# Modulation vectors of layers 1 and 2 computed in other stages of a three-layer kernel

## The edit

The first long convolution (aconv) computes the shift of layer 1 for the context vector alone, where it computed it for both vectors. The latent vector's shift of layer 1 moves to the first output stage (aout), its gate from there to the second convolution (bconv), and the shift of layer 2 from there to the second heads (bhead), which now compute eight chunks (shift and scale of layer 2), one for each head, in place of four, one for every two heads. So beside two of a head's four weight tiles there are four modulation tiles each in place of two.

```diff
-MODS = [("mod0", 4, 1), ("aconv", 4, 1), ("ahead", 4, 1), ("aout", 4, 1), ("bconv", 4, 1), ("bhead", 4, 1),
+MODS = [("mod0", 4, 1), ("aconv", 4, 1), ("ahead", 4, 1), ("aout", 4, 1), ("bconv", 4, 1), ("bhead", 8, 1),
         ("bout", 4, 1)]
...
-MOD_OF = {"mod0": ((0, 1), 32), "aconv": ((2, 3), 0), "ahead": ((2, 3), 16), "aout": ((2,), 32),
-          "bconv": ((4,), 0), "bhead": ((4,), 16), "bout": ((4,), 32)}
+MOD_OF = {"mod0": ((0, 1), 32), "aconv": ((3,), 0), "ahead": ((2, 3), 16), "aout": ((2,), 0),
+          "bconv": ((2,), 32), "bhead": ((4,), 0), "bout": ((4,), 32)}
...
                     if c + "head" in CHUNK0:
-                        mods(c + "head", i, range(MOD_TILES // 2), MOD_TILES // 2)
+                        per = MOD_TILES // 2 if c == "a" else MOD_TILES
+                        mods(c + "head", i, range(per), per)
...
-                step(0, attn=False)
-                step(1, norm=False, norm2=False, half=1)
-                step(2, norm2=False, chunk=1)
-                step(3, chunk=1, half=1)
-                loop(pe, 2, N_HEADS // 2, two_steps)
-                step(N_HEADS, proj=False, chunk=N_HEADS // 2)
+                if c == "a":
+                    step(0, attn=False)
+                    step(1, norm=False, norm2=False, half=1)
+                    step(2, norm2=False, chunk=1)
+                    step(3, chunk=1, half=1)
+                    loop(pe, 2, N_HEADS // 2, two_steps)
+                    step(N_HEADS, proj=False, chunk=N_HEADS // 2)
+                else:
+                    step(0, attn=False, norm=False, half=1)
+                    step(1, norm=False, norm2=False, chunk=1, half=1)
+                    step(2, norm2=False, chunk=2, half=1)
+                    loop(pe, 3, N_HEADS, lambda i: step(i, chunk=i, half=1))
+                    step(N_HEADS, proj=False, chunk=N_HEADS)
...
                         if proj and phase in CHUNK0 and p in (1, 2):
-                            mod_tiles(phase, chunk, (4 * half + 2 * p - 2, 4 * half + 2 * p - 1))
+                            mod_tiles(phase, chunk, (4 * half + 2 * p - 2, 4 * half + 2 * p - 1) if c == "a" else
+                                      range(4 * p - 4, 4 * p))
...
-                else:
+                elif c == "a":
                     step(0, attn=False, norm=False)
                     step(1, norm=False, half=1)
                     loop(dve, 1, N_HEADS // 2, two_steps)
+                    step(N_HEADS, proj=False)
+                else:
+                    step(0, attn=False, norm=False, half=1)
+                    step(1, norm=False, chunk=1, half=1)
+                    loop(dve, 2, N_HEADS, lambda i: step(i, chunk=i, half=1))
                     step(N_HEADS, proj=False)
```

## The computation

```python
sh_l, sc_l, g_l = jnp.split(jax.nn.silu(c) @ w_mod[l] + b_mod[l], 3, axis=-1)
sh_c, sc_c, g_c = jnp.split(jax.nn.silu(c_ctx) @ w_mod[l] + b_mod[l], 3, axis=-1)
hl = xl * (1.0 + sc_l[:, None, :]) + sh_l[:, None, :]
hc = xc * (1.0 + sc_c) + sh_c
# projection, short convolution, attention in 8 heads, pooling, output projection
xl_new = _layernorm(DEEPNORM_ALPHA * xl + g_l[:, None, :] * out_l, ln_g[l], ln_b[l])
...
# second block, layer 2
shift, scale, gate = jnp.split(c_act @ w_ada[l] + b_ada[l], 3, axis=-1)
h = x * (1.0 + scale) + shift
```

## Baseline

| what | value |
|---|---|
| time, median of 3 runs | 3694.35 us (3692.41 to 3698.99) |
| the profiled execution's own time | 3697.44 us |
| its span | 3695.9 us |
| PE (TensorE) busy | 3438.7 us, 93% |
| DVE (VectorE) busy | 2290.7 us, 62% |
| ACT (ScalarE) busy | 1303.5 us, 35% |
| modulation products on DVE (`scalar_tensor_tensor`, x568) | 412.2 us, 750 ns each |
| `w_lo` on DVE (x296) | 677.5 us, 2290 ns each |
| loads of modulation tiles by GpSimd's queue (x216, 512 KB) | median 4.6 us from issue to landing |
| TensorE clock granted, mean | 0.964 of full speed |

### One profiled run, no edit

The page is one execution under the profiler, slowest core; times in us unless marked ns, Lnnn a source line. Parts: engine busy times, 40 slices in busy tenths (PEclk is TensorE's granted clock), DMA queues, the critical chain, the costliest instruction groups (busy, mean ns, idle before and its releaser), DMA issues.

```text
span 3695.9 us, 48538 instructions
## 1 busy us (share of the span) xinstructions
PE 3438.7 (93%) x16800; PEld 2716.5 (74%) x16800; DVE 2290.7 (62%) x2909; ACT 1303.5 (35%) x1730; POOL 209.9 (6%) x396
## 2 busy tenths in 40 slices
PE   8699998899999999998799999999998988998996
PEld 2299988678767777788688777777875777787784
DVE  5455655787676775656555576765655888544433
ACT  0044543432333433225522344433226212344323
POOL 1000000000000000110000000000110000000000
PEclk9889999999999999998899999999999999999998
DMA  9944445445222222563455232321652222221231
GB/s 359 291 151 177 159 154 213 151 170 197 106 103 100 105 97 72 215 215 138 177 197 180 105 113 107 107 95 72 220 189 91 91 79 91 76 78 63 104 115 65
DMA packets 95164, 516.32 MB, mean 140 GB/s; under 512 B 11536, under 2 KB 11568, under 8 KB 55760
## 3 DMA queue, kind: packets, MB, share of 16 engines
q1 hardware_dynamic: 51328, 343.95, 25.6%
q0 software_dynamic: 43728, 170.91, 13.6%
HBM read 492.80 MB, written 22.02 MB: 139 GB/s over the span
## 4 chain that ended last, share of the span: by engine, by line
PE 64%; DVE 14%; issue 7%; DVEq 6%; DMA 4%; ACT 4%; ACTq 1%; POOL 0%; SPq 0%; POOLq 0%; PEldq 0%
PE acc L990 18%; PE acc L991 18%; PE acc L992 18%; DVE xy L1860 5%; PE pv L1070 2%; DVE w_lo L1367 2%; DVE gates L1414 2%; DVEq L1859 2%; PE S L1051 2%; PE S L1229 2%; DVEq L1403 1%; DMA xy<-in_wm 1%; ACT w_hi L540 1%; PE misc L1211 1%; PE S L1059 1%
## 5 line engine op out<-in xcount | busy, mean ns | idle before, releaser
L990 PE MATMUL acc<-h_hi,w_hi 128*128 128x512 f32 (+1 forms) x4736 | 1757.0, 371 | 146.9 <-DVE h_lo L1373 68.5
L991 PE MATMUL acc<-h_lo,w_hi 128*128 128x512 f32 (+1 forms) x4736 | 1715.3, 362 | 0.0
L992 PE MATMUL acc<-h_hi,w_lo 128*128 128x512 f32 (+1 forms) x4736 | 1714.2, 362 | 0.0
L990 PEld LDWEIGHTS acc<-h_hi,w_hi 128*128 128x128 f32 x4736 | 911.2, 192 | 340.8 <-issue 127.3
L992 PEld LDWEIGHTS acc<-h_hi,w_lo 128*128 128x128 f32 x4736 | 911.3, 192 | 135.8
L991 PEld LDWEIGHTS acc<-h_lo,w_hi 128*128 128x128 f32 x4736 | 912.9, 193 | 130.7 <-issue 6.5
L1367 DVE TENSOR_TENSOR w_lo<-raw,w_hi 128x2048 fp32r<-128x2048 f32 x296 | 677.5, 2290 | 394.9 <-ACT w_hi L540 389.0
L540 ACT ACTIVATE w_hi<-raw 128x2048 fp32r<-128x2048 f32 x296 | 564.8, 1908 | 6.7 <-DVEq L1358 6.2
L540 ACT ACTIVATE ev<-acc 128x512 f32<-128x512 f32 (+1 forms) x210 | 110.8, 532 | 1014.5 <-PE acc L992 980.6
L1414 DVE SCALAR_TENSOR_TENSOR gates<-gates,csil 128x512 f32<-128x512 f32 x568 | 412.2, 750 | 85.2 <-DMA gates<-in_wm 49.7
L540 ACT ACTIVATE work<-S,small 128x768 f32<-128x768 f32 (+1 forms) x160 | 129.0, 812 | 278.3 <-DVE small L1512 278.2
(11 more groups left out here) (202 smaller groups left out, 2146.3 us busy)
## 6 DMA issues: line engine op xcount, KB each, us to landing
raw<-in_w SPq DMA_DIRECT2D x296, 1024.0 KB, 4.8
gates<-in_wm POOLq DMA_DIRECT2D x216, 512.0 KB, 4.6
xy<-in_wm SPq DMA_DIRECT2D x32, 1024.0 KB, 10.6
x_d<-xy POOLq DMA_DIRECT2D x2, 4096.0 KB, 13.9
vtok<-in_wm POOLq DMA_DIRECT2D x8, 512.0 KB, 7.3
qb<-x_d POOLq DMA_DIRECT2D x16, 256.0 KB, 3.3
kb<-x_d POOLq DMA_DIRECT2D x16, 256.0 KB, 4.0
out_y<-xy POOLq DMA_DIRECT2D x4, 1024.0 KB, 4.1
```

The costliest lines, as they stand in the source:

```text
L990: mm(o, w_hi[:, w], h_hi[:, x], start=n == 0, stop=False)
L991: mm(o, w_hi[:, w], h_lo[:, x], start=False, stop=False)
L992: last = mm(o, w_lo[:, w], h_hi[:, x], start=False, stop=n == len(ks) - 1)
```

## Measured

Change in run time: +1.9%.

The changed kernel takes 3765.07 us (median, 3762.50 to 3766.65), the kernel before 3696.05 us beside it: a ratio of 1.0187, with a 95% interval from 1.0169 to 1.0204. It is 69 us slower.

A forecast was written before the change was run, and what follows sets the result against it. The prediction took TensorE, 93% busy, to set the pace in most stages, VectorE mattering only where its queue runs late. From 3694 us, minus 9 (first convolution), plus 76 (second heads), plus 2 (column reductions): 3763 us, range 3728 to 3785.

The forecast's parts named there:

- the direction and the cause: Whole kernel: slower, chance 0.94, as VectorE's added products and transfer waits delay TensorE in the second heads.
- There was no slack on VectorE in the second heads: Second heads: TensorE waits only 1.6 us for VectorE's map, against 18.1 us in the first heads, so almost no slack.
- The waits for the third and fourth tile: Second heads: with 4.6 us to landing, these tiles are used up at about 8.4 and 10.1 us, against 3.25 us.
- The sum for the second heads: Second heads: 11.7 us per head over about 6.5 heads, 76 us, plus 2 us for column reductions.
- the added column sums: Second heads: four more column reductions on TensorE cost 2 us.
- the count of the heads: Second heads: about 6.5 heads count, as head 0 has no attention beside it and head 1 no norm.
- The 11.7 us of a head: Second heads: delay per head from two groups of products, 6.7 + 5 us after slack.
- the slack: Second heads: the first delay meets 0.3 us of slack, the second perhaps 2 us.
- The gain in the first convolution: First convolution of layer 1: 9 us come back of the 12.9 us TensorE waited for w_lo.
- the growing wait: First convolution of layer 1: single-vector tiles outrun their transfers, as in the second convolution with 35.0 us of waits.

## Afterwards

### Why the prediction was right, and which of its terms were off

The prediction said 3763 us and the kernel took 3765 us; the direction and the cause were right. That the number came within 2 us is luck: the gain was taken as 9 us and was 16 to 18, the cost was taken as 78 us and was 89, and the two misses cancel.

**The main cause.** The kernel is 69 us slower because the second heads take 89 us more (548.5 us against 459.2), and the first convolution of layer 1 gives back only 16 to 18. In the second heads, beside each of two weight tiles of a head, VectorE has the products of four modulation tiles in place of two, with two slots for them. The third and the fourth tile are asked for only when the first and second have been used, and VectorE waits for them in the middle of its queue, ahead of the `w_lo`, the maxima and the softmax map that TensorE's next transposes need. With the products kept and the added loads left out, the stage took 492.9 us and the kernel 3707.2 us: 56 us of the 89 are waits for these transfers, and 34 us the products with four added column sums on TensorE. With the loads kept and TensorE's waits filled with unused products, so that its granted clock stood at 1.00 in place of 0.93, the stage still took 544.2 us: the clock is not the main cause.

**There was no slack on VectorE in the second heads: right.** The prediction took it from TensorE's waits for the map: 1.6 us in the second heads, 18.1 us in the first heads with twice the products per weight tile. With the added products but no added loads, the second heads took 492.9 us, close to the first heads' 482 to 485 us. Where one stage of a kernel already has the load that the other is to get, it is the best row to read.

**The waits for the third and fourth tile: right, somewhat too large each.** The prediction took 4.6 us from issue to landing, the median over the kernel, and expected a group of products to grow from 3.25 to 10.1 us. The group took 9.7 us: the third tile was used 3.4 us after its issue, the fourth 4.4 us after. The median of the loads in this stage was 3.7 us:

```profile
gates<-in_wm POOLq DMA_DIRECT2D x64, 512.0 KB, 3.7
```

The Trainium skill, "DMA: Bandwidth & Descriptors", section "Anatomy of one DMA — SWDGE (gpsimd) path", fits a load from this queue as 2.0 us and its bytes at 436 GB/s. For 512 KB that gives 3.2 us, an estimate. The trace comes near it for the third tile (3.4 us); the fourth, issued 1.7 us behind it, took 4.4 us.

**The sum for the second heads: too small, 78 us against 89.** The prediction gave each head 11.7 us and took 6.5 heads, 76 us, with 2 us for the added column sums; the first two heads, the one without attention beside it and the one behind it, counted as half a head together. Between the same weight tiles these two heads took 4.9 and 8.3 us more, 13.3 together where about 6 had been reckoned: here the count of the heads was too low. The other six took 76.1 us more together, 12.7 each. With TensorE's waits filled and its clock at 1.00, the same six took 70.5 us more, 11.8 each: so about 1 us a head goes with the clock, which the prediction put at nothing (one trace of each). The 11.7 us of a head came out by two sizes that cancel. In one head that can be followed in the traces, the two groups of products delayed VectorE by 12.8 us up to the map of the fourth weight tile, and 1.0 us of it had come back by the next map; the prediction had expected 14 us and 2.3 us back, so the slack was less than half as large as taken. For the column sums the prediction had no row. One of them takes TensorE about 0.8 us (the next instruction follows at 2218.54), so four are some 3 us where TensorE sets the pace, an estimate:

```profile
2217.74 0.95 PE L1010 MATMUL misc<-ones,gates 128*128 128x1 f32 x8
```

**The gain in the first convolution: the step that failed, 9 us against 16.** The prediction took TensorE's waits for `w_lo` there, 12.9 us, as the most that could come back, and took off a part, because tiles with half the products are used up before the next transfer lands. With this part of the change alone the kernel took 3680.2 us, 15.8 us less than before, and the stage fell from 212.5 to 196.4 us, while the waits fell only from 12.9 to 5.2 us. What set the pace in the stretches with waits was VectorE: it was busy for 177.6 of the 212.5 us and waited 11.1 us for modulation tiles besides. With one vector alone it was busy for 136.0 us and waited 31.8 us for them, so the growing wait was foreseen rightly, but the sum started from the wrong limit (VectorE's wait for the tiles, before and then with this part alone):

```profile
DVE gates L1414 <- DMA gates<-in_wm: 11.1, 8, 2.1
```

```profile
DVE gates L1414 <- DMA gates<-in_wm: 31.8, 13, 4.5
```

From one `w_lo` to the next, early in the stage, there went 12.9, 15.8 and 14.7 us before, and 10.6, 13.1 and 12.1 us after. The timeline shows one such stretch, first before and then after:

```profile
706.54 2.28 DVE L1367 TENSOR_TENSOR w_lo<-raw,w_hi 128x2048 fp32r<-128x2048 f32 x1
708.74 1.42 DVE L1707 TENSOR_TENSOR xy<-xy,kb 128x256 f32<-128x256 f32 x4
710.25 1.98 DVE L1715 TENSOR_TENSOR qb<-qb,vtok 128x256 f32<-128x256 f32 x4
712.32 5.89 DVE L1414 SCALAR_TENSOR_TENSOR gates<-gates,csil 128x512 f32<-128x512 f32 x8
719.48 2.90 DVE L1414 SCALAR_TENSOR_TENSOR gates<-gates,csil 128x512 f32<-128x512 f32 x4 [1.26 <-DMA gates<-in_wm]
722.29 2.28 DVE L1367 TENSOR_TENSOR w_lo<-raw,w_hi 128x2048 fp32r<-128x2048 f32 x1
```

```profile
703.24 2.28 DVE L1375 TENSOR_TENSOR w_lo<-raw,w_hi 128x2048 fp32r<-128x2048 f32 x1
705.44 1.42 DVE L1721 TENSOR_TENSOR xy<-xy,kb 128x256 f32<-128x256 f32 x4
706.96 1.97 DVE L1729 TENSOR_TENSOR qb<-qb,vtok 128x256 f32<-128x256 f32 x4
709.02 3.25 DVE L1422 SCALAR_TENSOR_TENSOR gates<-gates,csil 128x512 f32<-128x512 f32 x4
714.85 1.58 DVE L1422 SCALAR_TENSOR_TENSOR gates<-gates,csil 128x512 f32<-128x512 f32 x2 [2.57 <-DMA gates<-in_wm]
716.35 2.29 DVE L1375 TENSOR_TENSOR w_lo<-raw,w_hi 128x2048 fp32r<-128x2048 f32 x1
```

The second `w_lo` comes 15.75 us after the first in the kernel before and 13.11 us in the kernel after; twelve products are six, and 1.3 us of the gain go to a longer wait for the third tile. TensorE's waits understate this: its mean granted clock in the stage was 0.95 before and 0.99 after, and its busy time fell by 12.7 us, so a part of the time lost to VectorE's pace looks to have passed with TensorE busy but slow. That is read from the two traces and not shown by a run of its own. To keep TensorE busy in three of these waits, without the change, gave nothing: 3698.0 us, no difference to before. So a higher clock alone does not bring the gain, and VectorE has to have less to do. How the 16 us are shared out over the stage was not taken apart.

**The clock.** It was no term of the prediction, and at about 4 to 6 us it was a small one. In the second heads the granted clock fell from 1.00 to 0.93 in the mean; read in stretches of 4 us it falls to 0.50, the lower level of 1.2 GHz, while TensorE stands still in a long wait, and rises again once it works (window, length, PE busy, granted clock, DMA share, GB/s; after):

```profile
2212.00:2216.00 4.00, 2.78 (x13) 1.00 0.55 171
2216.00:2220.00 4.00, 0.00 (x0) 0.86 0.88 306
2220.00:2224.00 4.00, 2.50 (x9) 0.50 0.11 47
2224.00:2228.00 4.00, 4.00 (x16) 0.78 0.61 196
```

The Trainium skill, "TensorE: Matmul & The Clock Gate", section "HAM oscillation — how this bites in real kernels", describes such falls after waits and counts as their cost half of the time spent at the lower level. By that rule the cost here would be 38 us, an estimate: a mean of 0.93 over 548 us is 77 us at half speed, half of it lost. The trace shows such falls, but not that cost: with unused products in the waits, the clock stood at 1.00 and the kernel took 3760.5 us, 4.5 us less than the changed kernel. The measurement decides. The likely reason is that a faster TensorE mostly reaches its next wait for VectorE earlier.

### What to carry to other kernels

An engine's busy share does not tell whether it can take more work: VectorE was busy for 62% of the kernel and still could not take 48 us of products more in the second heads, where it was busy for 64%. Look instead at each stretch between two results that another engine needs, and count the instructions and the waits for transfers in it. With two slots, a group of four tiles in one place waits for the third and the fourth, here 2.5 and 1.1 us. Spreading the tiles so that only two stand in a group, or more slots, should avoid that; no run here tried it. When one engine sets the pace, the waits of another engine for it are no upper bound for what less work on it brings (here 12.9 us of waits, 16 us of gain). Compare instead how far apart the pacing engine's own results come.

### What the runs showed of the hardware that was not expected

- The half clock after a wait was nearly free where TensorE waited for another engine: at a mean granted clock of 0.93 and of 1.00 over the same stage, the stage took 548.5 and 544.2 us.
- In the two groups of products of one head, a load of 512 KB from GpSimd's queue was used 3.4 us after its issue when it was the first of two, and 4.4 and 4.3 us when another had been issued 1.7 us ahead. So the second wait is shorter (1.07 us against 2.47 us in the first group) but not zero.
